# A hybrid decoder layer: the value tiles are computed before the memory products, and the order of the work is laid anew

**Profile.** How to read it: one execution, slowest core, us unless ns; L and a number is a source line. 1 busy time by engine, 2 the same in 40 slices (tenths; PEclk the granted TensorE clock), 3 DMA queues, 4 the chain that set the end, 5 groups by cost and what they waited for, 6 DMA issues and landing times.

```text
span 261.5 us, 3384 instructions; the slowest of 8 cores (256.6 to 261.5 us)
## 1 busy us (share of the span) xinstructions
PE 236.1 (90%) x1371; PEld 201.0 (77%) x1371; DVE 166.9 (64%) x228; ACT 116.0 (44%) x153; POOL 2.9 (1%) x19
## 2 busy tenths in 40 slices
PE   7799899995799999997797989998999999997892
PEld 6588699995688777774586767898888888885781
DVE  0549359027859769589698898886847196107923
ACT  1656697024341199743562272414384431133313
POOL 4000000000000000000000000000000000000000
PEclk9799999999779999999799999999999999999999
DMA  5999991979305733144049000039950004090002
GB/s 134 322 305 356 325 287 46 306 200 317 148 0 160 271 94 79 40 163 160 0 140 326 18 1 3 0 130 185 343 226 3 0 0 160 3 286 34 0 3 81
DMA packets 10191, 36.99 MB, mean 141 GB/s; under 512 B 1216, under 2 KB 4288, under 8 KB 7616
## 3 DMA queue, kind: packets, MB, share of 16 engines
q1 hardware_dynamic: 9744, 36.48, 43.4%
q10 hardware_dynamic: 432, 0.29, 0.5%
HBM read 35.20 MB, written 0.52 MB: 137 GB/s over the span
## 4 chain that ended last, share of the span: by engine, by line
DVE 36%; PE 30%; DMA 13%; ACT 12%; issue 3%; SPq 3%; DVEq 0%; ACTq 0%
PE ps L496 20%; DVE wlo L1177 9%; DMA m_raw<-in_mem_t 8%; ACT whi L872 4%; DVE keep L1328 3%; DVE k_m L1312 3%; PE ps L843 3%; DMA nat<-in_x 3%; DMA nat<-in_mem 3%; SPq L377 2%; DVE beta L1334 2%; PE ps L790 2%; DVE q_m L1312 2%; DVE nat L1149 1%; DVE k_m L1322 1%
## 5 line engine op out<-in xcount | busy, mean ns | idle before, releaser
L496 PE MATMUL ps<-whi,ht 128*128 128x512 f32 (+1 forms) x224 | 49.5, 372 | 1.1 <-ACT whi L872 0.7
L1177 DVE TENSOR_TENSOR wlo<-wraw,whi 128x2048 fp32r<-128x2048 f32 x16 | 36.5, 2286 | 12.3 <-ACT whi L872 12.0
L496 PEld LDWEIGHTS ps<-whi,ht 128*128 128x128 f32 x224 | 38.0, 193 | 7.4 <-ACT whi L872 0.9
L872 ACT ACTIVATE whi<-wraw 128x2048 fp32r<-128x2048 f32 (+1 forms) x24 | 33.5, 1408 | 10.4 <-DMA wraw<-in_w_mem_kv 4.0
L496 PE MATMUL ps<-ht,whi 128*128 128x512 f32 x128 | 32.3, 399 | 0.0
L496 PEld LDWEIGHTS ps<-ht,whi 128*128 128x128 f32 x128 | 23.2, 188 | 5.3 <-issue 0.8
L496 PE MATMUL ps<-wlo,ht 128*128 128x512 f32 (+1 forms) x112 | 24.7, 363 | 0.2 <-DVE wlo L1177 0.2
L496 PE MATMUL ps<-vhi,ht 128*128 128x264 f32 x128 | 19.5, 312 | 3.3 <-DVEq L1220 3.3
L496 PEld LDWEIGHTS ps<-wlo,ht 128*128 128x128 f32 x112 | 18.9, 189 | 3.3 <-DVE wlo L1177 0.4
L496 PEld LDWEIGHTS ps<-vhi,ht 128*128 128x128 f32 x128 | 18.7, 216 | 3.6 <-DVEq L1220 3.6
L549 PE MATMUL ps<-ht,whi 128*128 128x512 f32 x64 | 17.9, 418 | 1.9 <-ACT whi L872 1.9
(11 more groups left out here) (259 smaller groups left out, 369.4 us busy)
## 6 DMA issues: line engine op xcount, KB each, us to landing
wraw<-in_w_in SPq DMA_DIRECT2D x14, 1024.0 KB, 8.2
nat<-in_x SPq DMA_DIRECT2D x4, 1024.0 KB, 10.4
x_raw<-in_x_t SPq DMA_DIRECT2D x7, 512.0 KB, 13.4
out_raw<-in_w_out SPq DMA_DIRECT2D x3, 1024.0 KB, 13.8
wraw<-in_w_mem_kv SPq DMA_DIRECT2D x2, 1024.0 KB, 21.1
m_raw<-in_mem_t SPq DMA_DIRECT2D x1, 1024.0 KB, 20.8
vraw<-in_w_in SPq DMA_DIRECT2D x1, 1024.0 KB, 24.8
nat<-in_mem SPq DMA_DIRECT2D x1, 1024.0 KB, 7.0
```

The costliest lines, as they stand in the source:

```text
L496: last = pe.matmul(dst, stat(i, k), move(j, k), start=(n == 0), stop=(n == 3 * KT - 1))
L872: return act.activation(dst, src, f, **kwargs)
L1177: dve.tensor_tensor(wlo[:, slot, :, :], wraw[:, slot, :, :], whi[:, slot, :, :].bitcast(F32), ALU.subtract).then_inc(w_lo, 1)
```

**Timings so far.**

- time, median of 2 runs: 263.07 us (262.35 to 263.8)
- time of the profiled execution: 263.25 us
- its span on the slowest core (core 4): 261.5 us; all cores 256.6 to 261.5 us
- granted clock of core 4: 0.973 of full speed
- TensorE busy: 236.1 us, 90% of the span
- VectorE busy: 166.9 us, 64%
- ScalarE busy: 116.0 us, 44%
- low part of one panel on VectorE (out wlo): x16, 2286 ns each
- DMA: 36.99 MB

**Computes.**

```python
h = rmsnorm(x, g_pre)                      # x: (1, 1024, 1024) float32
u = h @ w_in                               # w_in: (1024, 4104)
(q_m, k_m, v_m, o_m, z_m, i_m, f_m, q_s, k_s, v_s, z_s, q_c, z_c) = jnp.split(u, split_idx, axis=-1)
# group 1, mLSTM, 4 heads x 128: conv(4)+SiLU on q_m and k_m, gates i_m and f_m, chunks of 128 tokens
# group 2, stick-breaking attention, 4 heads x 64
z = einsum("bthd,bshd->bhts", qb, kb) * scale
sp = softplus(z)
log_beta = z - sp
log_1m = where(strict, -sp, 0.0)
suffix = cumsum(log_1m, axis=3, reverse=True) - log_1m
a = where(strict, exp(log_beta + suffix), 0.0)
out = einsum("bhts,bshd->bthd", a, vb)
# group 3, softmax attention, 4 heads x 64, into 256 memory tokens
kv = rmsnorm(mem, g_mem) @ w_mem_kv        # mem: (1, 256, 1024)
k_c, v_c = jnp.split(kv, 2, axis=-1)
y = concatenate([y_m, y_s, y_c], axis=-1) @ w_out
x = x + rmsnorm(y, g_post)
```

**Change tried.** The value tiles (v_s) stand directly behind the keys k_s; the memory products come behind them, and their DMAs behind four of the five blocks of x in natural layout. The factors of the tokens and those of the memory tokens are computed, turned into diagonals and spread separately. In the scores of a head, the product with the queries' low part reads all 128 rows of the stacked keys instead of 64. The fillers between the steps of the heads and the memory attention stand in another order, and ScalarE's and VectorE's orders follow. Left out below: ScalarE's part, VectorE's order in the heads, and the shifted fillers of the memory attention.

```diff
@@ -57,8 +57,8 @@
 PW = 256
 GW = 2 * H
 SLOTS = 4
-SLOT_OF = {"k_s": 0, "mem_k": 1, "mem_v": 2, "v_s": 3, "q_s": 0, "q_c": 1, "k_m0": 2, "q_m0": 3, "z_s": 0, "z_c": 1,
-           "q_m1": 2, "k_m1": 3, "v_m0": 0, "v_m1": 1, "o_m0": 2, "o_m1": 3, "z_m0": 2, "z_m1": 3, "out3": 0}
+SLOT_OF = {"k_s": 0, "v_s": 3, "mem_k": 1, "mem_v": 0, "q_s": 2, "q_c": 3, "k_m0": 1, "q_m0": 0, "z_s": 2, "z_c": 3,
+           "q_m1": 1, "k_m1": 0, "v_m0": 2, "v_m1": 3, "o_m0": 0, "o_m1": 1, "z_m0": 0, "z_m1": 1, "out3": 2}
 PANELS = list(SLOT_OF)
 PANEL_NO = {name: n for n, name in enumerate(PANELS)}
 
@@ -75,10 +75,13 @@
 KEY_PIECES = [(0, 0, HALF), (0, HALF, S)] + [(k, 0, S) for k in range(1, KT)]
 KEY_WEIGHTS = [(0, 1), (1, 2), (2, 4), (4, 8)]
 NATURAL = [(0, 2), (2, 4), (4, 6), (6, 8), (NT, NT + 2)]
-
-
-BANK = {"k_s00": 0, "k_s01": 1, "k_s10": 2, "k_s11": 3, "mem_k0": 4, "mem_k1": 5, "mem_v0": 0, "mem_v1": 1}
-BANK |= {f"v_s{t}": (2, 3, 0, 1, 4, 5, 2, 3)[t] for t in range(NT)}
+NATURAL_IN = (0, 1, 0, 1, 1)
+NATURAL_NO = (1, 1, 2, 2, 3)
+
+
+BANK = {"k_s00": 0, "k_s01": 1, "k_s10": 2, "k_s11": 3}
+BANK |= {f"v_s{t}": (4 + t) % 6 for t in range(NT)}
+BANK |= {"mem_k0": 0, "mem_k1": 1, "mem_v0": 2, "mem_v1": 3}
 BANK |= {"q_sc": 2, "k_m00": 0, "k_m01": 1, "k_m10": 2, "k_m11": 3, "q_m0": 0, "q_m1": 1, "z_sc": 2, "q_m2": 3,
          "q_m3": 2, "k_m20": 0, "k_m21": 1, "k_m30": 2, "k_m31": 3, f"v_m{OWN}": 1,
          "o_m": 0}
...
@@ -389,19 +392,27 @@
             key_weights(3)
             for i in range(5, len(KEY_PIECES)):
                 x_piece(i)
+            panel("v_s")
+            sp.dma_start(gw_raw[:, :, :], w_gate).then_inc(s_gw, 16)
+
+            def natural(i):
+                t0, t1 = NATURAL[i]
+                sp.dma_start(nat[NATURAL_IN[i]][:, :, :], mem3 if t0 == NT else x3[:, t0:t1, :]
+                             ).then_inc(s_nat[NATURAL_IN[i]], 16)
+
+            for i in range(4):
+                if i >= 2:
+
+                    sp.wait_ge(sq_act, i - 1)
+                    sp.wait_ge(sq_dve, i - 1)
+                natural(i)
             panel("mem_k")
             sp.dma_start(m_raw[:, :, :], mem_t).then_inc(s_mt, 16)
+            sp.dma_start(gate_par[:, :], gate_in).then_inc(s_gate, 16)
             panel("mem_v")
-            panel("v_s")
-            sp.dma_start(gw_raw[:, :, :], w_gate).then_inc(s_gw, 16)
-
-            for i, (t0, t1) in enumerate(NATURAL):
-                if i >= 2:
-
-                    sp.wait_ge(sq_act, i - 1)
-                    sp.wait_ge(sq_dve, i - 1)
-                sp.dma_start(nat[i % 2][:, :, :], mem3 if t0 == NT else x3[:, t0:t1, :]).then_inc(s_nat[i % 2], 16)
-            sp.dma_start(gate_par[:, :], gate_in).then_inc(s_gate, 16)
+
+            sp.wait_ge(bc_done, 1)
+            natural(4)
 
             def low_keys(h):
...
@@ -571,73 +585,77 @@
                     key_pass(KT - 1, half, a, 0, 1)
                     key_pass(KT - 1, half, a, 1, 0).then_inc(pj_done, 1)
 
+            own = slice(PRIOR, S)
+            wait_high("v_s")
+            pe.wait_ge(gw_hi, 1)
+            pe.wait_ge(gw_lo, 1)
+
+            def spread_factors(tiles, b):
+
+                for first in range(tiles.start, tiles.stop, 4):
+                    some = slice(first, min(first + 4, tiles.stop))
+                    for part in range(2):
+                        last = pe.matmul(bank(b + (first - tiles.start) // 4, P * (some.stop - first)), ones_r[:, :],
+                                         diag[part][:, some, :], start=(part == 0), stop=(part == 1))
+                last.then_inc(bc_done, 1)
+
+            for t in range(NT):
+                tokens(f"v_s{t}", "v_s", t)
+                if t == 5:
+                    pe.wait_ge(diag_ready, 2)
+                    spread_factors(slice(0, NT), 6)
+
             for k in range(KT):
                 pe.wait_ge(lo_done, len(KEY_PIECES) + k + 1)
                 for n in range(2):
                     features(f"mem_k{n}", "mem_k", n, slice(0, NM), 2 * k, 2 * k + 2, src=mtp)
-            for n in range(2):
-                features(f"mem_k{n}", "mem_k", n, slice(0, NM), LOW, src=mtp)
-
-            wait_high("mem_v")
-            for t in range(2):
-                tokens(f"mem_v{t}", "mem_v", t)
-
-            own = slice(PRIOR, S)
-            wait_high("v_s")
-            pe.wait_ge(gw_hi, 1)
-            pe.wait_ge(gw_lo, 1)
-            for t in range(NT):
-                tokens(f"v_s{t}", "v_s", t)
-                if t == 6:
-
-                    pe.wait_ge(diag_ready, 2)
-                    pe.wait_ge(kc_copied, 2)
-                    pe.wait_ge(bank_free[4], 2)
-                    pe.wait_ge(bank_free[5], 2)
-                    for first in range(0, NT + 2, 4):
-                        tiles = slice(first, min(first + 4, NT + 2))
-                        for part in range(2):
-                            last = pe.matmul(bank(4 + first // 4, P * (tiles.stop - first)), ones_r[:, :],
-                                             diag[part][:, tiles, :], start=(part == 0), stop=(part == 1))
-                    last.then_inc(bc_done, 1)
-
-
-            tokens_pair("q_sc", "q_s", OWN, 0, LOW)
 
             pe.wait_ge(lf_ready, 1)
+            pe.wait_ge(bc_ready, 1)
             pe.matmul(bank(7, OWN * H, H), tri[:, 0, :], lf[:, 0:OWN, :], start=True, stop=False, skip_group_check=True)
             pe.matmul(bank(7, OWN * H), ones[:, :], lf_behind[:, :, :], start=False, stop=False, skip_group_check=True)
             pe.matmul(bank(7, H, NT * H), tri[:, 1, :], lf[:, OWN, :], start=False, stop=True, skip_group_check=True
                       ).then_inc(sums_done, 1)
-            tokens_pair("q_sc", "q_s", OWN, LOW)
-
-            def half_tile(a, half, first=0, end=3 * KT):
-                features(f"k_m{a}{half}", f"k_m{a // 2}", a % 2, slice(HALF * half, HALF * half + HALF), first, end)
-
-
-            half_tile(0, 0, 0, KT)
+            for n in range(2):
+                features(f"mem_k{n}", "mem_k", n, slice(0, NM), LOW, src=mtp)
+
+            wait_high("mem_v")
+            tokens("mem_v0", "mem_v", 0, 0, LOW)
+
             pe.wait_ge(gm_ready, 1)
             pe.transpose(bank(7, P, 0, H), gm[:, :], ident[:, :])
             pe.transpose(bank(7, P, P, H), la[:, OWN, :], ident[:, :]).then_inc(gmt_done, 1)
-            half_tile(0, 0, KT, LOW)
-
+            tokens("mem_v0", "mem_v", 0, LOW)
+            tokens("mem_v1", "mem_v", 1)
+
+            pe.wait_ge(diag_ready, 4)
+            pe.wait_ge(bank_free[4], 2)
+            spread_factors(slice(NT, NT + 2), 4)
 
             pe.wait_ge(mrow_ready, 1)
-            pe.wait_ge(bc_ready, 2)
             pe.matmul(bank(6, H), ones[0:H, :], mdiag[:, :], start=True, stop=True)
             pe.transpose(bank(6, H, H), mrow[:, 0, :], ident[0:H, 0:H])
             for h in range(H):
                 last = pe.matmul(bank(7, P, P * h), sel[:, h, :], mrow[:, 1, :], start=True, stop=True)
             last.then_inc(ct_done, 1)
-            half_tile(0, 0, LOW)
+
+            tokens_pair("q_sc", "q_s", OWN)
+
+            def half_tile(a, half, first=0, end=3 * KT):
+                features(f"k_m{a}{half}", f"k_m{a // 2}", a % 2, slice(HALF * half, HALF * half + HALF), first, end)
+
+            half_tile(0, 0, 0, LOW)
 
             pe.wait_ge(qt_ready, 1)
+            pe.wait_ge(bc_ready, 2)
+            pe.wait_ge(bank_free[5], 2)
             for m in range(2):
                 pe.transpose(bank(4, P, P * m), sq[:, P * m:P * m + P], ident[:, :])
             for h in range(H):
                 last = pe.transpose(bank(5, P, P * h), q_twice[:, h, :, :].rearrange("p a e -> p (a e)"), ident[:, :])
             last.then_inc(qt_done, 1)
-            half_tile(0, 1)
+            half_tile(0, 0, LOW)
+            half_tile(0, 1, 0, KT)
 
             pe.wait_ge(q_ready, 2)
             pe.wait_ge(q_low, 1)
...
@@ -677,8 +695,7 @@
                     keys = slice(HALF * n, HALF * n + HALF)
 
                     pe.matmul(bank(4 + n), q_hi[:, h, :], k[:, keys], start=True, stop=False)
-                    pe.matmul(bank(4 + n), head_part(qs_lo, h)[:, h, :], head_part(k, h)[:, keys], start=False,
-                              stop=(n == 0))
+                    pe.matmul(bank(4 + n), qs_lo[:, h, :], k[:, keys], start=False, stop=(n == 0))
                 pe.matmul(bank(5, P, HALF - P), identb[:, :], maskb[:, :], start=False, stop=True).then_inc(z_done, 1)
 
             def sb_turn(h, part):
@@ -728,40 +745,39 @@
 
 
             sb_scores(0)
+            half_tile(1, 1)
+
+            sb_turn(0, 0)
+            sb_scores(1)
+            sb_turn(0, 1)
             own_queries(0)
             own_queries(1)
             part_of("z_sc", "z_s", 0)
 
-            sb_turn(0, 0)
-            sb_scores(1)
-            part_of("z_sc", "z_s", 1)
-            sb_turn(0, 1)
-            part_of("z_sc", "z_s", 2)
-            own_queries(2)
-
             sb_turn(1, 0)
```

(195 more changed lines are left out.)

63 lines of the change are left out of this document (20 added, 43 removed).

**Estimate beforehand.** TensorE was taken to bound the kernel where it has work, losing time where VectorE comes late. Gains of 3 us (front), 2 us (heads) and 1 us (full rows) summed to 6 us: 257.0 us, from 251 to 262.

**Outcome.** Change in run time: +3.6%.

The changed kernel takes 273.79 us (median of 11 runs), the kernel before 264.09 us (median of 10). The ratio is 1.036, with a 95% interval from 1.0324 to 1.0396: slower by 9.5 us (0.036 of 264.09).

What follows compares the result with a forecast made beforehand.

Steps and rivals of the forecast that it cites:

- the sum: Whole kernel: gains of 3 us at the factors and gate sums, 2 us in the heads, 1 us in scores, 6 us together.
- The heads: In the heads: the long filler behind the first scores and the new order save about 2 us of TensorE's waits.
- The front: Value tiles to gate sums: some 8 us of loss nearly vanishes, a new wait of 3 to 5 us comes, net 3 us.
- Full rows: Scores' products in the heads: reading full rows saves up to 2.7 us over sixteen products, counted as 1 us.
- The prediction's strongest case for the other side: Gate-sums wait of 6 us with low clock, turns waiting as before: about 261 us, within 2% (chance of within 2%: 0.42).

**Why the prediction was wrong.**

The prediction was 257.0 us (251 to 262), faster; the measured time is 273.79 us, slower by 9.5 us. The main cause is a weight panel that arrives late: the new slot table puts it behind a panel that is read for long, and this costs 5.5 us. The order of the memory attention and the heads costs another 4.5 us, and all the rest -0.5 us, which is within the measurement. These three come from taking the changed kernel back part by part; the first two are each known within some 2 us.

**What the sum left out: where the panels land.** This is the largest part. The prediction went by the order of instructions and had no term for the slot table. In the new table the output-gate panel o_m0 takes the slot of k_m1, whose last reader is the last key tile. So it is requested at 176.87 us, together with o_m1, its high part is ready at 186.3 us, and TensorE stands 3.90 us with a low clock behind it, in a stretch where it had waited 0.9 us. With o_m0 and o_m1 exchanged in the table and nothing else altered, the kernel took 269.11 us (ratio to before 1.0152, not 1.036). The same exchange in the kernel before, which puts its o_m0 behind k_m1, made 273.42 of 264.87 us. The cause is shown in both directions; the size differs (5.5 and 8.3 us), as in the kernel before both panels then come late. The lines were in the diff; that a panel's start is set by the last reader of its predecessor in the slot was readable from the wait in the panel's DMA code.

**The heads: 2 us of gain became a loss.** The prediction said that the long filler behind the first scores and the new order would save 2 us of waits for shares (the product that VectorE makes in the chain of a head, which TensorE then turns). With the old order of all engines from the memory scores on, and all else as in the changed kernel with the panels exchanged, the kernel took 264.67 us in place of 269.11. Some 2 us of it come from the memory attention, where a shorter filler leaves a wait of 2.0 us for the softmax. The rest is in the heads: 55.7 us from the first scores to the turning of the four heads' results in place of 53.1, for the same products. The filler behind the first scores does start the heads 3.5 us sooner than in the kernel before, but it is work that is only moved into them, and they did not become shorter. Moving single steps did not help either. With VectorE's copies of the turns moved forward in the kernel with the panels exchanged, the waits aimed at fell from 9.1 to 1.1 us in sum, others came up, and the kernel took 269.26 us. With TensorE's second turns moved behind the fillers, in the kernel with the panels exchanged and the gates' work early on VectorE, it was slower (268.05 us against 264.89 us without that move). Of the 2.6 us between 55.7 and 53.1, 1.9 us are the same products taking longer (46.0 us busy against 44.1), at a granted clock of 0.91 against 0.97 over the stretch, and 0.7 us are idle time. Which single place of the new order brings the lower clock is not shown.

**The front: the mechanism was right, the size was off.** The prediction said that the waits of 3.3 and 1.8 us behind the sixth value tile would nearly vanish, that VectorE's work ahead of the gate sums (TensorE's sums over the gates' logarithms, which a scan on VectorE prepares) would make a new wait of 3 to 5 us, and that 3 us would be left. The old waits vanished. The new one was 7.0 us on the slowest core of the profile (4.2 to 6.2 us on its other cores, 4.6 to 6.5 us on the slowest cores of four other kernels with the same front), with a granted clock of 0.66 from 60 to 75 us, and nothing was left. The term mis-sized is VectorE's queue ahead of the gates: the scan was ready at 66.6 us, TensorE at 59.7. The prediction listed two low parts, the memory pieces and the scaling of the keys, 10.1 us; from the diagonals to the scan VectorE took 18.0 us, with the copies of the eight value tiles (some 6 us) and the gates' own chain (2.0 us) unlisted, against 11.1 us of work on TensorE. When the scaling of the keys and one low part were moved behind the gates, the wait fell to 1.74 us and the kernel took 264.89 us in place of 269.11.

**Full rows: right on the engine, nothing in the time.** The prediction counted 1 us of at most 2.7, from an estimated 0.26 us for each product. The scores' products went from 0.43 to 0.23 us apart. That saves 2.7 us in all, not sixteen times 0.20, as the first of a head's four products gains only 0.10. Put alone into the kernel before, full rows gave 264.83 against 263.87 us: the waits for VectorE in the heads grew from 6.0 to 9.2 us. TensorE does not set the pace there.

The Trainium skill, in "TensorEngine Tiling (Array Packing)", section "Key Properties", says that going from one tiling mode to another drains TensorE. The traces agree: with 128 and 64 rows in turn the products start 0.43 us apart, with 128 rows in all 0.23 us.

The prediction's strongest case for the other side, a wait of 6 us at the gate sums and unchanged turns, described the front well. By its own terms it comes to 262 us (1 us of gain left), not the 261 it states, and it stopped there because it too knew nothing of the panels.

**What to carry to other kernels.**

When a change renames buffers or slots, follow every slot to the end of the kernel: the transfer cannot start before the last reader of what lay there, so the panel whose predecessor is read longest should be the one needed last. Before counting a gain on TensorE in a stretch with a chain over several engines, ask whether the chain gets shorter; in this kernel fillers moved, turns moved and cheaper products changed where TensorE waited, and none of them made the kernel faster. Work that moves ahead on the busiest helper engine must be summed up to the next result that TensorE reads, with every small piece between, and not only up to the one that the change is about.

**What the runs showed of the hardware.**

One kernel, the changed one with the panels exchanged and three turns moved, took 280.5 to 281.5 us in its four runs. In the profile of one its granted clock was 0.79 to 0.80 from 75 to 240 us on all 8 cores, and on the slowest core eight 512-column products took 2.10 us from start to start, 1.81 without the moved turns. It is no wait and no effect of the altered instructions, since it began 40 us ahead of them. In the fourth run cores 0, 1, 4 and 5 had 0.856 to 0.867 over the span and 276.7 to 278.8 us, while cores 2, 3, 6 and 7 had 0.964 to 0.980 and 261.4 to 266.7 us. A kernel with the same turns and the gates early had 0.942 to 0.982 on its eight cores. The Trainium skill, in "TensorE: Matmul & The Clock Gate", section "Seeing it yourself", describes a peak-current limiter that holds a whole die at 13/16 of full speed, 0.81, once three of its cores run dense products. The level fits the profiled run. The rest does not: in the fourth run two cores of each die had the low clock and two did not, and in the profile of the kernel before all eight cores had 0.962 to 0.986 with TensorE busy for 90% of the span on the slowest. The measurement decides here, and no run shows what set the low clock off.
